# Four parts of tokens by the last unit they touch, and three tiles' gates inside the unit loop, in a hybrid encoder block

### What does this kernel compute?

```python
h = h + concat([a, s]) @ w_out
# combine[t, g, e]: one group per token, two experts in it, their weights
for g in range(4):
    hg = silu(einsum('td,edf->tef', t, w_gate[g])) * einsum('td,edf->tef', t, w_up[g])
    hg = hg * combine[:, g, :, None]
    out = out + einsum('tef,efd->td', hg, w_down[g])
h = h + out
gate = sigmoid(rmsnorm(h, g_ple) @ ple_gate_w + ple_gate_b)
h = h + gate * (p @ ple_proj_w)
return rmsnorm(h, g_final)
```

### What does the change do?

A token's last unit now decides its part: up to unit 15, 22, 25, or later (`DONE`). Three tiles are early. Tile 0 is fetched after unit 18, tile 1 after unit 22, tile 2 after unit 25; their gate products stand at units 21, 25 and 26. The gate weights are loaded at pieces 65 and 67 of the weight stream in place of 82 and 86, slots leave the stream sooner, `p` is fetched and projected earlier, and the projection stands at units 13 to 19. The rows of `pairs_d` that no unit writes were zeroed by four scatters ahead of the first unit's; now one transfer in the front zeroes all of `pairs_d`. Only tile 3 is left after the last unit, and it is stored by one transfer in place of two.

```diff
-EARLY = 2
+EARLY = 3
+DONE = (15, 22, 25)
...
-        P_ROWS, P_PROJ = 15, (17, 19, 21, 23)
-        T_BANK = ((0, 6), (7, 0), (4, 5), (6, 7))
+        P_ROWS, P_PROJ = 11, (13, 15, 17, 19)
+        T_BANK, GT_BANK = ((0, 6), (0, 6), (6, 7), (4, 5)), ((7, 0), (7, 0), (6, 7), (4, 5))
+        EARLY_AT, FETCHED_AT = (21, 25, 26), (18, 22, 25)
...
-        KEPT = {10: 22, 11: 22, 16: 38, 17: 38, 0: 60, 1: 60, 2: 60, 3: 60, 18: 58, 20: 60, 19: 76, 21: 61}
+        KEPT = {10: 10, 11: 11, 16: 36, 17: 36, 0: 40, 1: 40, 2: 40, 3: 40, 18: 38, 9: 51, 20: 56, 19: 57, 21: 57, 4: 87}
...
-        G_LOAD = (82, 86)
+        G_LOAD, PPW_LOAD = (65, 67), 34
...
                 if p == G_LOAD[0]:
-                    sp.wait_ge(gu_ps, 23)
-                    sp.wait_ge(dn_ps, 22)
+                    sp.wait_ge(gu_ps, 16)
+                    sp.wait_ge(dn_ps, 14)
                     load_gate(0, ld_wple)
...
@@ scalar, in the front
+            act.wait_ge(eps_set, 2)
+            act.dma_start(dr(pairs_d, 0, [[16 * 512, P], [P, 64], [1, P]]), at(logit, ALL, 0, [[0, 64], [1, P]])
+                          ).then_inc(ld_dt, 16)
...
@@ vector, the unit loop
-                step(e)
+                step(e, {22: 1, 26: 3, 27: 5}.get(e))
...
-                if e == 24:
+                if e == 20:
                     early_sum(0)
-                if e == 25:
+                if e == 21:
                     turned_g_ple(0)
                     root3(0)
                     dve.wait_ge(ld_bias, BIAS_IN)
                     gate(0)
+                if e == 24:
                     early_sum(1)
-                if e == 26:
-                    gate(1)
+                if e == 25:
                     turned_g_ple(1)
                     root3(1)
                     gate(2)
-                if e == 27:
-                    gate(3)
+                    early_sum(2)
+                if e == 26:
+                    turned_g_ple(2)
+                    root3(2)
+                    gate(4)
...
@@ gpsimd, the unit loop
-            seq(pool.memset(at(moe, ALL, M_Y + 2 * 512, [[1, 512]]), 0.0))
-            for x in range(NU - LOW // 2, NU):
-                rows_out(2, sidx_all[:, x:x + 1], ys_stored[2])
...
+                for t in range(EARLY):
+                    if e == FETCHED_AT[t]:
+                        for k in range(YBUF):
+                            pool.wait_ge(ys_stored[k], 16 * len(range(k, DONE[t] + 1, YBUF)))
+                        least(pool, dn_ps, 26 if t == 2 else 0)
+                        if t == 1:
+                            pool.wait_ge(pp_ps, 2 * NT)
+                        fetch(t, ld_pairs[t])
...
@@ tensor, the unit loop
-                if e == 25:
-                    early_turned(0)
+                if e in EARLY_AT:
+                    early_turned(EARLY_AT.index(e))
                     pe.wait_ge(ld_wple, WPLE_IN)
-                    gate(0)
-                if e == 26:
-                    early_turned(1)
-                    gate(2)
+                    gate(2 * EARLY_AT.index(e))
...
-                if e == 25:
+                if e in EARLY_AT:
                     pe.wait_ge(ld_wple1, WPLE1_IN)
-                    gate(1)
-                if e == 26:
-                    gate(3)
+                    gate(2 * EARLY_AT.index(e) + 1)
                 down_step(e)
...
@@ tensor, after the loop
-            for t in range(EARLY, NT):
-                combined(t)
-            turned_h(2)
-            gate(4)
-            turned_h(3)
-            for n in range(5, 2 * NT):
+            combined(NA)
+            turned_h(NA)
+            for n in range(2 * NA, 2 * NT):
                 gate(n)
```

More of the change, by code:

```diff
@@ L95, in constants @@
     tie = np.where((np.arange(P) >= FIRST) & (np.arange(P) < NE), -np.arange(P), -1.0e6).astype(np.float32)[:, None]
-    return np.ascontiguousarray(np.concatenate([ident, tri, ones, edge, lower, pair, half, tie, count], 1),
+    unit = [FIRST + r if r < HIGH else FIRST + HIGH + (r - HIGH) // 2 for r in range(SORTED)]
+    part = np.broadcast_to(np.array([sum(u > d for d in DONE) for u in unit], np.float32), (P, SORTED))
+    return np.ascontiguousarray(np.concatenate([ident, tri, ones, edge, lower, pair, half, tie, count, part], 1),
                                 np.float32)
-C_ID, C_TRI, C_ONE, C_EDGE, C_LOW, C_PAIR, C_HALF, C_TIE, C_NUM, C_END = (
-    0, 128, 256, 384, 448, 456, 464, 465, 466, 594)
+C_ID, C_TRI, C_ONE, C_EDGE, C_LOW, C_PAIR, C_HALF, C_TIE, C_NUM, C_PART, C_END = (
+    0, 128, 256, 384, 448, 456, 464, 465, 466, 594, 618)
 def at(t, parts, off, dims):
@@ L175, in build @@
         inv_i = sb("inv_i", NT, I32)
-        out_i = sb("out_i", 2, I32)
         slot_i = sb("slot_i", 2 * NT, I32)
@@ L221, in build @@
         RW_TF, RW_KEY, RW_POS, RW_HOT, RW_NUM, RW_MOST, RW_AUX, RW_TOK = 0, 32, 56, 64, 96, 97, 112, 256
-        RW_LOWS, RW_LOW, RW_E, RW_A, RW_V, RW_W, RW_SRC, RW_PA = 98, 128, 160, 168, 176, 180, 192, 264
+        RW_LOWS, RW_LOW, RW_E, RW_LAST, RW_X, RW_G, RW_N, RW_W, RW_P = 98, 128, 160, 176, 180, 200, 220, 224, 240
+        RW_LACK, RW_FLAG, RW_SRC, RW_PA = 244, 246, 64, 264
         PS_LOW, PS_POS = 256, 304
@@ L294, in build @@
         COUNTED, ORDERED, PERMUTED, PLACED = 1, 2, 3, 4
-        HOT, LISTED, TURNED, CLASSED, AUX, INVERTED, SPREAD = 1, 2, 3, 6, 12, 15, 15 + 2 * (NT - EARLY)
+        HOT, LISTED, TURNED, CLASSED, AUX, INVERTED, SPREAD = 1, 2, 3, 6, 12, 13, 13 + 2 * (NT - EARLY)
         AUX_STORED, AUX_BACK = 16 * (1 + NT), 16 * (1 + NT + 3)
@@ L375, in build @@
         O_SLOT, O_Y = 5 * PIECE, (NU - 3) % YBUF
-        M_GF, M_BP = 4096, 5120
+        E_GF, E_BP = E_PIN, E_PIN + DM
         def pairs_at(t):
-            return ((ring, 10 * PIECE), (ring, 11 * PIECE), (big, 3 * PIECE), (ring, 4 * PIECE))[t]
+            return ((ring, 9 * PIECE), (ring, 10 * PIECE), (ring, 4 * PIECE), (ut, 0))[t]
         def out_at(t, col, width):
@@ L407, in stores @@
         def stores(e):
-            return 16 * (e // YBUF + LOW // 2 * (e % YBUF == 2))
+            return 16 * (e // YBUF)
         x_d = A["x"].rearrange("b s d -> (b s) d")
@@ L415, in build @@
         out_d = out.rearrange("b s d -> (b s) d")
-        out_half = out.rearrange("b s (n d) -> (b s n) d", n=2)
         block = ctx.enter_context(nc.Block())
@@ L570, in _ @@
                     load_gate(1, ld_wple1)
-                if AFTER[p] == 34:
-                    sp.wait_ge(gu_ps, 12)
+                if p == PPW_LOAD:
+                    sp.wait_ge(gu_ps, 5)
+                    sp.wait_ge(dn_ps, 3)
                     sp.dma_start(at(ring, ALL, E_PPW, [[DM, 2], [1, DM]]),
@@ L576, in _ @@
                 weights(sp, p, sorted_at)
+            sp.wait_ge(sort_sb, AUX)
             with sp.If(most(sp) > CAP):
@@ L590, in _ @@
                 pass
-            sp.wait_ge(stored, 16 * (NT + 1))
+            sp.wait_ge(stored, 16 * NT)
         @block.scalar
@@ L910, in _ @@
                     act.wait_ge(slot_done, 1)
-                if e == 24:
[L912 to L915, removed]
-                if e == 24:
-                    norm3(0)
+                y_out(e)
+                if e == P_PROJ[-1]:
+                    act.wait_ge(pp_ps, 2 * NT)
+                    act.dma_start(at(ring, ALL, E_BP, [[1, DM]]), dr(A["ple_gate_b"], 0, [[0, P], [1, DM]])
+                                  ).then_inc(ld_bias, 16)
+                    act.dma_start(at(ring, ALL, E_GF, [[1, DM]]), dr(A["g_final"], 0, [[0, P], [1, DM]])
+                                  ).then_inc(ld_fin, 16)
+                if e == 20:
+                    norm3(0)
+                if e == 22:
+                    sigmoid(0)
+                    sigmoid(1)
+                if e == 24:
+                    norm3(1)
                 if e == 25:
-                    norm3(1)
-                    for n in range(3):
+                    sigmoid(2)
+                    norm3(2)
+                if e == 26:
+                    for n in range(3, 6):
                         sigmoid(n)
-            sigmoid(3)
+            act.wait_ge(sort_sb, AUX)
             with act.If(most(act) > CAP):
@@ L945, in _ @@
                 pass
-            act.dma_start(at(moe, ALL, M_GF, [[1, DM]]), dr(A["g_final"], 0, [[0, P], [1, DM]])).then_inc(ld_fin, 16)
             warm(1)
@@ L956, in square_half @@
                                accum_out=at(small, ALL, col, [[1, 1]])).then_inc(ss_done, 1)
-            norm3(2)
             norm4(0)
@@ L961, in _ @@
             norm3(NT - 1)
-            sigmoid(4)
-            sigmoid(5)
-            warm(2)
             norm4(2)
@@ L1001, in _ @@
             dve.memset(at(small, ALL, S_EPS, [[1, 1]]), EPS).then_inc(eps_set, 1)
+            dve.memset(at(logit, ALL, 0, [[1, P]]), 0.0).then_inc(eps_set, 1)
             gdn = [[NS, 2], [1, NS]]
@@ L1198, in logits @@
             def logits(t):
+                if t == 0:
+                    dve.wait_ge(ld_dt, 64)
```

(157 more changed lines are left out.)

### What did one profiled run look like?

How to read it: one execution, slowest core, us unless ns; L and a number is a source line. 1 busy time by engine, 2 the same in 40 slices (tenths; PEclk the granted TensorE clock), 3 DMA queues, 4 the chain that set the end, 5 groups by cost and what they waited for, 6 DMA issues and landing times.

```text
span 518.9 us, 9326 instructions
## 1 busy us (share of the span) xinstructions
PE 455.6 (88%) x3669; PEld 242.9 (47%) x3669; DVE 227.3 (44%) x700; ACT 166.6 (32%) x272; POOL 170.5 (33%) x156
## 2 busy tenths in 40 slices
PE   3799999999999999988998999999995089989970
PEld 3355555744844458653444445445542044424430
DVE  2899949999133358542222222222110123237332
ACT  5633576647342334011111112211120030616232
POOL 1069999615100001242353243221203000272141
PEclk9999999999999999999899999999997669998995
DMA  8774200499499967899999999999999999751112
GB/s 299 139 203 92 66 0 3 144 143 209 153 348 420 421 270 283 299 387 419 420 367 408 417 417 411 418 420 420 418 419 382 413 410 421 312 235 42 41 41 81
DMA packets 59479, 145.37 MB, mean 280 GB/s; under 512 B 27279, under 2 KB 36051, under 8 KB 47145
## 3 DMA queue, kind: packets, MB, share of 16 engines
q1 hardware_dynamic: 51800, 123.94, 65.6%
q0 software_dynamic: 7072, 19.72, 9.8%
q10 hardware_dynamic: 560, 1.09, 0.6%
HBM read 137.11 MB, written 13.68 MB: 291 GB/s over the span
## 4 chain that ended last, share of the span: by engine, by line
PE 63%; DMA 16%; DVE 5%; SPq 4%; issue 4%; ACT 3%; POOL 2%; POOLq 0%; DVEq 0%
PE bank L1931 57%; DMA moe<-v_d,gidx_all 6%; DMA big<-in_exp_w_up_dram 6%; SPq L471 3%; DMA h<-v_d,inv_i 3%; DMA pairs_d<-moe,sidx_all 1%; PE bank L2366 1%; PE bank L2031 1%; ACT moe L597 1%; DVE moe L981 1%; PE bank L2021 1%; PE bank L2194 1%; PE bank L2387 1%; PE bank L2440 1%; DVE h L1528 1%
## 5 line engine op out<-in xcount | busy, mean ns | idle before, releaser
L1931 PE MATMUL bank<-ring,moe 128*32 128x256 f32 (+2 forms) x1472 | 111.2, 411 | 2.2 <-DVE moe L981 1.4
L1793 POOL DMA_INDIRECT pairs_d<-moe,sidx_all x30 | 29.9, 997 | 146.1 <-ACT moe L597 107.4
L1931 PEld LDWEIGHTS bank<-ring,moe 128*32 128x32 f32 (+1 forms) x1472 | 54.3, 113 | 41.8 <-issue 14.5
L1931 PE MATMUL bank<-ring,ut 128*128 128x512 f32 x128 | 58.5, 614 | 1.1 <-DVE ut L981 1.1
L981 DVE TENSOR_TENSOR vrow<-moe,bank 64x128 f32<-64x128 f32 x56 | 16.3, 290 | 98.4 <-ACT moe L868 97.4
L1931 PE MATMUL bank<-ut,big 128*128 128x512 f32 x128 | 57.7, 597 | 1.6 <-ACT ut L609 1.6
L597 ACT ACTIVATE moe<-bank 128x512 f32<-128x512 f32 (+1 forms) x61 | 34.1, 581 | 76.8 <-PE bank L1931 60.3
L868 ACT ACTIVATE moe<-bank 64x256 f32<-64x256 f32 x28 | 10.6, 377 | 129.6 <-PE bank L1931 129.6
L1931 PE MATMUL bank<-big,moe 128*32 128x256 f32 (+1 forms) x464 | 40.9, 440 | 0.4 <-DVE moe L1485 0.4
L981 DVE TENSOR_TENSOR ring<-ring,bank 128x64 f32<-128x64 f32 (+1 forms) x142 | 39.5, 278 | 2.8
L1931 PEld LDWEIGHTS bank<-ring,ut 128*128 128x128 f32 x128 | 24.6, 196 | 31.9 <-issue 30.3
(11 more groups left out here) (253 smaller groups left out, 630.5 us busy)
## 6 DMA issues: line engine op xcount, KB each, us to landing
ring<-in_exp_w_gate_dram SPq DMA_DIRECT2D x21, 1024.0 KB, 16.5
ring<-in_exp_w_up_dram SPq DMA_DIRECT2D x18, 1024.0 KB, 19.3
ring<-in_exp_w_down_dram SPq DMA_DIRECT2D x17, 1024.0 KB, 14.7
big<-in_exp_w_up_dram SPq DMA_DIRECT2D x9, 1024.0 KB, 19.3
big<-in_exp_w_down_dram SPq DMA_DIRECT2D x9, 1024.0 KB, 24.6
big<-in_exp_w_gate_dram SPq DMA_DIRECT2D x5, 1024.0 KB, 14.9
ring<-in_ple_gate_w_dram SPq DMA_DIRECT2D x2, 2048.0 KB, 34.1
ut<-in_exp_w_up_dram SPq DMA_DIRECT2D x3, 1024.0 KB, 18.4
```

Of the source, the lines that this page charges most:

```text
L1793: pool.indirect_dma_start(pairs, bass.IndirectOffsetOnAxis(ap=index, axis=0), at(moe, ALL, M_Y + k * 512, [[1, 512]]), None, bounds_check= ...
L1931: return pe.matmul(o, a, b, start=start, stop=stop, skip_group_check=loose)
```

### How fast was the old version?

| what | value |
|---|---|
| median of 3 executions | 518.59 us (518.53 to 520.08) |
| the profiled execution's own time | 520.6 us |
| its span in the profile | 518.9 us |
| PE busy | 455.6 us (88%) |
| DVE, ACT, POOL busy | 227.3, 166.6, 170.5 us |
| read from HBM, written | 137.11 MB, 13.68 MB |
| mean granted TensorE clock | 0.957 of full speed |

### Faster or slower?

The kernel now needs 4.3% more time.

The changed kernel takes 541.18 us (median of 4, 538.95 to 543.64) against 518.56 us (median of 4): the ratio is 1.0433 (95% interval 1.038 to 1.0486), 22.6 us slower. The profiled execution took 538.95 us, its span is 537.3 us. PE is as busy as before (455.6 us there); what grew is the time in which it stands still.

A forecast was written before the change was run, and what follows sets the result against it. It took the kernel to be bound by the expert weight stream, then one round trip through memory. Sum: 518.6 - 14.3 - 14.6 - 15.3 + 10 + 11 + 25 = 520.4 us, range 510 to 530 us.

The forecast's parts named there:

- two gate products leave the end for unit 21, where PE runs ahead of the weights: Tile 0's two products move to unit 21, where PE was said to run ahead of the weights; 14.3 us leave the end.
- the stall ahead of the first tile's products goes: The old 14.6 us stall before the gate products goes, since tile 1 is fetched three units ahead.
- VectorE's late bias behind PE's last product goes: At the end, PE's last product at 489.4 us to VectorE's bias at 504.8 us: 15.3 us go with only tile 3 left.
- gate weights pass ahead of the last units, which then wait for weights: 4 MB of gate weights ahead of units 24 to 27 add 10 us; units 25 and 26 waiting for weights add 11 us.
- tile 2's store and fetch: Tile 2, fetched after unit 25 and turned at unit 26 with no unit between, adds a new stall of 25 us.
- the three gains: Two products leaving the end (14.3 us), the old stall going (14.6 us) and the late bias going (15.3 us).
- late weights: Gate weights passing ahead of units 24 to 27 (10 us) and units 25 and 26 waiting for weights (11 us).
- The prediction's rival: Stream over when tile 2 is fetched, round trip about 15 us, end near 510 us; faster by over 0.3% got 0.38.

### Why was the prediction wrong?

The prediction said 520.4 us within 510 to 530 us; 541.2 us were measured. **The main cause of the slowdown is the round trip of tile 2, behind which PE now has nothing left to do.** The tokens of tile 2 are done with unit 25, whose rows must be stored and fetched back before tile 2 can be summed. VectorE's program has that sum ahead of unit 26's hidden rows, and PE's program has nothing between unit 25 and the turning of these rows, with tile 2's products right behind it. PE stands still for 23.7 us there. With tile 2's sum freed of the trip (its experts' rows left out, the same instructions run) the kernel took 517.7 us, which is 23.5 us less and about the time before the change. The second cause is the place of tile 0's products: moved from unit 21 to unit 23, with nothing else changed, they gave 530.3 us, 10.9 us less. Both together gave 506.6 us; as tile 2's rows are left out there, that is no time of a whole kernel.

The trip itself is not new. In the kernel before, too, unit 25's rows were stored and tile 2 fetched behind them, on GpSimd's timeline before:

```profile
442.55 1.00 POOL L1793 DMA_INDIRECT pairs_d<-moe,sidx_all  x1 [37.08 <-ACT moe L597]
451.22 1.04 POOL L1811 DMA_INDIRECT big<-pairs_d,inv_i  x1 [7.67 <-issue]
```

VectorE began tile 2's sum at 464.06 us there, 21.5 us behind the store, and PE was busy for 20.7 of these 21.5 us: tile 1's two products and what was left of the last two units stood behind the store. In the changed kernel tile 1's products stand at unit 25, ahead of the store, and the last two units wait behind tile 2's sum.

The new wait is the one term that the prediction had about right (25 us, 23.7 measured). It failed on the gains set against it and on the weights; every other row of this table is wrong by over 10 us:

| step of the prediction | forecast us | what the traces show |
|---|---|---|
| two gate products leave the end for unit 21, where PE runs ahead of the weights | -14.3 | the end has two fewer, unit 21 pays for them (8.30 and 7.13 us): about 0 |
| the stall ahead of the first tile's products goes | -14.6 | 14.2 us went, waits of 4.2 and 12.5 us for tiles 0 and 1 came: +2.5 |
| VectorE's late bias behind PE's last product goes | -15.3 | misread; from PE's last product to the end 15.8 us before, 13.1 after: -2.7 |
| gate weights pass ahead of the last units, which then wait for weights | +10 and +11 | PE's waits for weights fell from 7.5 to 1.8 us: -5.7 |
| tile 2's store and fetch | +25 | 23.7 |

The measured column sums to 17.8 us, and the two spans differ by 18.4 us; smaller waits of both signs are left out. That the forecast was no further off is luck: by this table it counted the three gains 44.0 us too high and the costs 28.0 us too high.

The step that failed first is "unit 21, where PE runs ahead of the weights". The prediction took PE to be waiting for weights there, so that two products would cost nothing. A product can only be hidden where its engine waits, and PE did not wait there. The windows of the kernel before say so in one row (length, busy us of PE, PEld, DVE, ACT, POOL, PEclk, DMA share, GB/s):

```profile
340.00:370.00 30.00, 30.00 (x356) 14.88 (x352) 5.49 (x14) 6.21 (x12) 6.04 (x6) 1.00 1.02 418
```

A DMA share of 1.02 at 418 GB/s beside it does not mean that PE is fed late; both were full. So two products moved forward shifted units 22 to 24 back, and with them tile 1's fetch, whose 12.5 us wait is the return of the stall that was counted as gone: unit 22's rows left at 404.1 us instead of 379.2, and at 391.2 us, with that wait gone, when the products stood two units later. Most of the rest of the shift was there ahead of the products, and no run separates its causes. The prediction also charged 21 us for late weights. PE waited 1.8 us for them, and 4.3 us where both stalls were gone.

The second error is a plain misreading. The row with 6.88 us at 482.53 us was taken for PE's last product. It is only the piece of the chain before the chain left PE; PE's timeline of the kernel before has three products in a row there and ends at 503.1 us:

```profile
482.37 20.77 PE L1931 MATMUL bank<-ring,ut 128*128 128x512 f32 x48
```

So the last bias at 504.8 us came 1.6 us behind PE's last product, and no 15.3 us stood there to be won. This term gave 2.7 us and was 12.6 us too high, beside a miss of 20.8 us in all.

The prediction's rival was that the stream of weights is over when tile 2 is fetched, that store to turning then takes about 15 us rather than 25, and that the kernel ends near 510 us. Its condition held: the DMA moved 428 GB/s from 452 to 456 us and 34 GB/s from 460 to 464, where the fetch was issued. The way through memory alone did take 14.0 us (455.31 to 469.35), but VectorE's sum and the hidden rows behind it took another 8.7 us, so that 22.8 us passed from the store to the turning of tile 2 (455.31 to 478.08).

What stays open: no run kept the trip and moved tile 2's sum and products behind the last unit, so what its place alone costs is not shown. The last two units' other work on PE that could have stood in the gap is about 7.5 us (an estimate from the trace after: 3.66 + 1.92 + 1.92), so without tile 1's products there it would not have covered the wait. The earlier projection of the second input and the zeroing in the front had no runs of their own either. The first unit's hidden rows are turned on PE at 214.7 us after and 215.8 us before, so the zeroing cost nothing up to there.

### What carries over to other kernels?

Work on an engine can be hidden only where that engine's own row shows a wait; a full DMA beside a full PE gave no room here, and work moved forward there was paid at its full length and delayed what it now stood ahead of. Before results are sent through memory and fetched back inside a loop, count what the waiting engines have left to do in program order behind the store: here it was nothing for 23.7 us, where before the change 20.7 us of work had covered the same trip, and VectorE's in-order wait held back the next unit's rows as well. A piece of the chain of waits ends where the chain leaves the engine, not where the engine's work ends, so read the engine's timeline before calling something its last instruction.

### What did the runs show of the hardware?

VectorE's sum of a tile (four instructions) took 5.75 us beside GpSimd's additions (1.26 to 1.28 us each before the sum began, 1.59 to 1.81 us beside it), and 2.98 us with GpSimd idle. The page "SBUF — State Buffer" of the Trainium skill, section "SBUF: two separate sides", says that VectorE with two inputs in SBUF and a GpSimd instruction that reads SBUF take a shared pair of ports as an exclusive lock. The trace agrees: their recorded spans overlap, but from 470 us on the ends alternate, VectorE's at 471.8, 473.4 and 475.1 us and GpSimd's at 471.2, 472.9, 474.6 and 476.2, which fits one working while the other waits. By the difference of the two sums this lengthened the wait for tile 2 by about 2.8 us, an estimate: no run took the additions away and left the trip.

The granted clock was 0.50 (the 1.2 GHz level) in the window of 466 to 480 us, in which PE, idle since 453.9 us, began again at 477.6 us, and the first gate product behind that wait took 8.99 us against 7.13 us at full clock; behind the 4.2 us wait it was 8.30 us. A wait of PE thus cost a little beyond its own length here.
